# A hybrid decoder layer: norms of the next FFN tiles moved beside the up-projections, four residual buffers in the merge

**Profile.** The page is one execution under the profiler, slowest core; times in us unless marked ns, Lnnn a source line. Parts: engine busy times, 40 slices in busy tenths (PEclk is TensorE's granted clock), DMA queues, the critical chain, the costliest instruction groups (busy, mean ns, idle before and its releaser), DMA issues.

```text
span 2214.1 us, 38161 instructions; the slowest of 8 cores (2192.2 to 2214.1 us)
## 1 busy us (share of the span) xinstructions
PE 1882.6 (85%) x14125; PEld 1045.8 (47%) x14255; DVE 789.6 (36%) x1413; ACT 765.6 (35%) x1564; POOL 405.2 (18%) x460
## 2 busy tenths in 40 slices
PE   4979978999868799798889863979988999979998
PEld 2434454444424666566567642434433444634443
DVE  1123233242244464555646642223342232232311
ACT  1122233231255466465555520243451222222211
POOL 1000010010111322222232253222331010100101
PEclk9989988999989899899998975889999999989999
DMA  8952032026210000000031074740568320220201
GB/s 156 193 116 72 10 118 77 19 92 137 64 44 23 6 7 30 7 16 7 7 36 19 7 152 148 163 153 29 149 166 178 99 96 1 77 77 7 89 1 57
DMA packets 66012, 160.55 MB, mean 73 GB/s; under 512 B 15395, under 2 KB 33315, under 8 KB 60806
## 3 DMA queue, kind: packets, MB, share of 16 engines
q1 hardware_dynamic: 48886, 107.12, 15.0%
q0 software_dynamic: 16944, 50.97, 13.9%
HBM read 168.37 MB, written 42.65 MB: 95 GB/s over the span
## 4 chain that ended last, share of the span: by engine, by line
PE 70%; DVE 8%; issue 7%; ACT 6%; DMA 5%; POOL 2%; another core or an unknown queue 1%; DVEq 0%; SPq 0%; ACTq 0%; POOLq 0%
PE ps L516 15%; PE ps L519 15%; PE ps L536 13%; PE ps L955 5%; PE ps L605 5%; PE ps L962 2%; PE ps L988 2%; PE ps L764 2%; DVE acc L1412 1%; PE ps L794 1%; PE ps L769 1%; ACT P L1204 1%; DMA Xn<-x_p 1%; DVE nmax L1545 1%; DVE Sst L1567 1%
## 5 line engine op out<-in xcount | busy, mean ns | idle before, releaser
L516 PE MATMUL ps<-hT,wup 128*128 128x512 bf16 (+1 forms) x1727 | 370.1, 356 | 38.5 <-DVE hT L1300 21.8
L519 PE MATMUL ps<-hT,wup 128*128 128x512 bf16 (+1 forms) x1731 | 364.9, 352 | 1.7 <-issue 0.2
L536 PE MATMUL ps<-wdn,actT 128*128 128x512 bf16 x1466 | 329.2, 383 | 24.8 <-DMA wdn<-w_down 12.4
L1350 DVE TENSOR_TENSOR actT<-ps,sg 128x512 bf16<-128x512 f32 (+1 forms) x220 | 134.2, 611 | 536.7 <-PE ps L519 516.2
L1691 POOL TENSOR_TENSOR Xr<-Xr,tmp 128x1024 f32<-128x1024 f32 x51 | 119.6, 2345 | 1078.8 <-DVE tmp L1337 1038.8
L1055 ACT ACTIVATE sg<-ps 128x512 bf16<-128x512 f32 (+1 forms) x220 | 117.1, 533 | 506.1 <-PE ps L516 482.8
L516 PEld LDWEIGHTS ps<-hT,wup 128*128 128x128 bf16 x1760 | 162.5, 100 | 208.2 <-issue 49.5
L519 PEld LDWEIGHTS ps<-hT,wup 128*128 128x128 bf16 x1760 | 163.0, 100 | 173.5 <-issue 12.9
L536 PEld LDWEIGHTS ps<-wdn,actT 128*128 128x128 bf16 x1496 | 145.8, 99 | 201.0 <-issue 34.1
L605 PE MATMUL ps<-hB,wfm 128*128 128x512 bf16 (+1 forms) x840 | 184.9, 369 | 14.6 <-ACT acc L1102 5.9
L955 PE MATMUL ps<-hC,wgate 128*128 128x512 bf16 (+1 forms) x640 | 134.6, 355 | 16.5 <-DVE sga L1612 9.4
(11 more groups left out here) (255 smaller groups left out, 2444.9 us busy)
## 6 DMA issues: line engine op xcount, KB each, us to landing
wup<-w_up POOLq DMA_DIRECT2D x22, 1024.0 KB, 17.7
x_d<-Xr SPq DMA_DIRECT2D x34, 512.0 KB, 4.0
Xr<-x_d SPq DMA_DIRECT2D x34, 512.0 KB, 4.3
Xn<-x_d SPq DMA_DIRECT2D x17, 512.0 KB, 5.3
Xn<-x_p SPq DMA_DIRECT2D x16, 512.0 KB, 6.4
Xr<-x_p SPq DMA_DIRECT2D x16, 512.0 KB, 4.9
y_p<-Xr SPq DMA_DIRECT2D x16, 512.0 KB, 2.6
wdn<-w_down POOLq DMA_DIRECT2D x4, 1536.0 KB, 48.9
```

The source lines that it names most:

```text
L516: x = e.matmul(bank(k, b, T), lhsT=k.wup[:, j, 0, c, :], rhs=k.hT[:, c, 0:T], start=(c == 0), stop=(c == 7))
L519: x = e.matmul(bank(k, b + 1, T), lhsT=k.wup[:, j, 1, c, :], rhs=k.hT[:, c, 0:T], start=(c == 0), stop=(c == 7))
L536: x = e.matmul(bank(k, b + hh), lhsT=k.actT[:, j, i * 128:(i + 1) * 128], rhs=k.wdn[:, j, hh * 512:(hh + 1) * 512], start=(j == 0), stop=( ...
L1350: e.tensor_tensor(out=k.actT[:, j, 0:T], in0=bank(k, (i % 3) * 2 + 1, T), in1=k.sg[i % 2][:, 0:T], op=ALU.mult).then_inc(*S['actT'].by(w, ...
```

**Old kernel.**

| what | before |
|---|---|
| time, median of three (us) | 2213.97 |
| lowest to highest (us) | 2212.98 to 2351.89 |
| the profiled execution: its time / span of the slowest core (us) | 2215.59 / 2214.1 |
| spans of the eight cores (us) | 2192.2 to 2214.1 |
| granted TensorE clock, mean of a core, as a share of full speed | 0.924 to 0.930 |
| busy: TensorE / its weight loads | 1882.6 us (85%) / 1045.8 us (47%) |
| busy: VectorE / ScalarE / GpSimd | 789.6 (36%) / 765.6 (35%) / 405.2 us (18%) |
| chain that ended last: TensorE / VectorE / issue / ScalarE / DMA | 70 / 8 / 7 / 6 / 5% |
| DMA | 160.55 MB, mean 73 GB/s |

**Computes.**

```python
def rms_norm(x, w):
    xf = x.astype(jnp.float32)
    y = xf * lax.rsqrt(jnp.mean(xf * xf, axis=-1, keepdims=True) + EPS)
    return (y * w.astype(jnp.float32)).astype(x.dtype)

def swiglu_ffn(x, w_up, w_down):
    gate, up = jnp.split(x @ w_up, 2, axis=-1)
    return (jax.nn.silu(gate) * up) @ w_down

def decoder_layer(x, ...):
    x = x + 0.5 * rms_norm(swiglu_ffn(rms_norm(x, ffn1_norm_pre), ffn1_w_up, ffn1_w_down), ffn1_norm_post)
    m, nk, nv, nc, ns = parallel_mixers(rms_norm(x, mix_norm_pre), w_in, ...)
    x = x + rms_norm(m, mix_norm_post)
    x = x + 0.5 * rms_norm(swiglu_ffn(rms_norm(x, ffn2_norm_pre), ffn2_w_up, ffn2_w_down), ffn2_norm_post)
    return x, nk, nv, nc, ns
```

**Modification.** In the FFNs two of the next group's norms run on ScalarE and VectorE inside the up-projections (after blocks 8 and 11); their transposes follow the first half of the first tile's down projection, and the other tiles' norms and transposes follow in the next tiles. At the start all four first tiles are asked for before the small constants, two of them into the residual buffers. In the merge four residual buffers and two normed-output buffers replace two and one, SyncE asks for four residuals ahead, the load of a later merge group moves in SyncE's order, and the last four outputs use three bank pairs. The mixer transpose of the last FFN tile stands later in the mixer's plan. The diff, cut to its core:

```diff
@@ -25,6 +25,8 @@
 SAMPLE = 16
+NORM_AT = (8, 11)
 DOWN_PARTS = [(0, 6), (6, 12), (12, 17), (17, 22)]
@@ -125,6 +127,16 @@
     return [np.ascontiguousarray(a) for a in (cf, cb, cs)]
+def place(ph, n):
+    return n % 4 if ph == 1 else n % 2
+def normed(k, ph, n):
+    return k.tmps[n % 2] if ph == 1 else k.tmp[:, :]
@@ -315,10 +327,17 @@
         k.obC.append(r.put('obC%d' % i, [4, 4, 128], BF16))
+    k_end = r.at
+    k.Xs4 = [k.Xr[:, 0, :], k.Xr[:, 1, :]]
+    r = Region(nc, k_end, W + 135168)
+    for i in range(2):
+        k.Xs4.append(r.put('Xr%d' % (i + 2), [D], F32)[:, :])
     r = Region(nc, fence, end)
     k.mT = [r.put('mT%d' % i, [8, 512], BF16) for i in range(2)]
     k.sga = [r.put('sga%d' % i, [512], F32) for i in range(2)]
     k.sgb = [r.put('sgb%d' % i, [512], F32) for i in range(2)]
+    k.tmps = [k.tmp[:, :], r.put('tmp1', [D], F32)[:, :]]
...
@@ -363,13 +385,18 @@
-def next_tiles(groups, gi, i):
+def next_tiles(groups, gi):
     if gi + 1 >= len(groups):
         return []
-    n, m = len(groups[gi]), len(groups[gi + 1])
-    base = sum(len(g) for g in groups[:gi + 1])
-    return [base + j for j in range(m) if j * n // m == i]
+    base = first(groups, gi + 1)
+    return list(range(base, base + len(groups[gi + 1])))
+def normed_in(groups, gi, i):
+    rest = next_tiles(groups, gi)[2:]
+    return rest if len(groups[gi]) == 1 else rest[i:i + 1]
@@ -413,7 +440,7 @@
     plan = proj_units(0)
-    plan.insert(6, ('mtr',))
+    plan.insert(12, ('mtr',))
     parts = {}
@@ -479,14 +506,16 @@
-def pe_norm_transposes(q, k, w, places):
+def pe_norm_transposes(q, k, w, some, group):
     S = k.sig
-    for j, n in enumerate(places):
+    for n in some:
+        j = group.index(n)
         q.wait_ge(*S['hb'].at(w, n))
         if j == 0 and n > 0:
             q.wait_ge(*S['hT'].at(w, n - 1))
         if j >= 2:
-            q.wait_ge(*S['hT'].at(w, places[j - 2]))
+            q.wait_ge(*S['hT'].at(w, n - 2))
         pe_transpose(q, k, w, n, j % 2, k.hb[:, n % 2, :])
@@ -509,8 +538,8 @@
                 q.wait_ge(*S['post'].at(w, n0 - 1))
-            elif i == 2 and w == 2 and gi == 0:
-                q.wait_ge(*S['post'].at(1, 16))
+            elif i in (1, 2) and w == 2 and gi == 0:
+                q.wait_ge(*S['post'].at(1, 13 + i))
             b = (i % 3) * 2
@@ -527,8 +556,11 @@
                 q.wait_ge(*S['post'].at(w, n - 2))
+            elif i == 0 and w == 2 and gi == 0:
+                q.wait_ge(*S['post'].at(1, 16))
             elif i == 0 and w == 0 and gi > 0:
                 q.wait_ge(*S['hT'].at('m', n - 1))
+            nxt = next_tiles(FFN_GROUPS, gi)
             for hh in range(2):
@@ -536,7 +568,12 @@
                 x.then_inc(*S['out_mm'].by(w, n, hh))
-            pe_norm_transposes(q, k, w, next_tiles(FFN_GROUPS, gi, i))
+                if hh == 0 and i == 0:
+                    pe_norm_transposes(q, k, w, nxt[:2], nxt)
+                elif hh == 0:
+                    pe_norm_transposes(q, k, w, normed_in(FFN_GROUPS, gi, i - 1), nxt)
+            if nt == 1:
+                pe_norm_transposes(q, k, w, normed_in(FFN_GROUPS, gi, 0), nxt)
             if w == 0 and i >= 1:
@@ -966,11 +1003,15 @@
     q.wait_ge(*S['mm'].at(78))
-    pe_norm_transposes(q, k, 2, [0, 1])
-    pe_output(q, k, 4, 0, 6)
-    pe_norm_transposes(q, k, 2, [2, 3])
-    for i in range(1, 4):
-        pe_output(q, k, 4, i, 6 if i % 2 == 0 else 4)
+    pe_norm_transposes(q, k, 2, [0, 1], [0, 1, 2, 3])
+    for i in range(4):
+        pe_output(q, k, 4, i, LAST_OUT[i])
+        if i == 1:
+            pe_norm_transposes(q, k, 2, [2, 3], [0, 1, 2, 3])
+LAST_OUT = (6, 2, 4, 6)
@@ -978,11 +1019,12 @@
     q.wait_ge(*S['mT'].at(gi, 7))
-    if gi < 4 or i < 2:
-        if n > 0:
-            q.wait_ge(*S['post'].at(1, n - 1) if gi < 4 or i == 0 else S['mm'].at(79))
-    else:
-        q.wait_ge(*S['post'].at(1, n - 2))
+    if gi == 4 and i in (1, 2):
+        q.wait_ge(*S['mm'].at(79))
+    elif gi == 4 and i == 3:
+        q.wait_ge(*S['post'].at(1, n - 3))
+    elif n > 0:
+        q.wait_ge(*S['post'].at(1, n - 1))
     for hh in range(2):
...
@@ -1008,9 +1050,9 @@
     s = n % 2
-    q.wait_ge(*S['Xn_in%d' % s].at(w, n))
+    q.wait_ge(*norm_loaded(k, w, n))
     q.wait_ge(*S['sq'].so_far())
-    e.activation(out=k.sqj[:, :], in_=k.Xn[:, s, :], func=AF.Square, accum_out=k.ssq[:, s:s + 1]).then_inc(*S['sq'].by(w, n))
+    e.activation(out=k.sqj[:, :], in_=norm_source(k, w, n)[:, s, :], func=AF.Square, accum_out=k.ssq[:, s:s + 1]).then_inc(*S['sq'].by(w, n))
     q.wait_ge(*S['sq'].at(w, n))
@@ -1055,8 +1097,10 @@
                 act_mixer_norm(q, k, n0 - 1)
+            if i in (NORM_AT[0], NORM_AT[1]) and NORM_AT.index(i) < len(next_tiles(FFN_GROUPS, gi)):
+                act_norm(q, k, w, next_tiles(FFN_GROUPS, gi)[NORM_AT.index(i)])
         for i in range(nt):
-            for m in next_tiles(FFN_GROUPS, gi, i):
+            for m in normed_in(FFN_GROUPS, gi, i):
                 act_norm(q, k, w, m)
@@ -1239,10 +1283,10 @@
                 act_norm(q, k, 2, c8 // 2 - 2)
-    act_norm(q, k, 2, 2)
-    act_norm(q, k, 2, 3)
     for i in range(4):
-        act_post(q, k, 1, first(MERGE_GROUPS, 4) + i, 6 if i % 2 == 0 else 4)
+        if i < 2:
+            act_norm(q, k, 2, 2 + i)
+        act_post(q, k, 1, first(MERGE_GROUPS, 4) + i, LAST_OUT[i])
...
@@ -1331,10 +1375,10 @@
     q.wait_ge(*S['gpost_in'].at(ph))
-    if n > 0:
-        q.wait_ge(*S['x_add'].at(ph, n - 1))
+    if n >= (2 if ph == 1 else 1):
+        q.wait_ge(*S['x_add'].at(ph, n - (2 if ph == 1 else 1)))
     for hh in range(2):
-        x = e.scalar_tensor_tensor(out=k.tmp[:, hh * 512:(hh + 1) * 512], in0=bank(k, b + hh), scalar=k.r1[:, 0:1],
+        x = e.scalar_tensor_tensor(out=normed(k, ph, n)[:, hh * 512:(hh + 1) * 512], in0=bank(k, b + hh), scalar=k.r1[:, 0:1],
                                    in1=k.gpost[:, hh * 512:(hh + 1) * 512], op0=ALU.mult, op1=ALU.mult)
...
@@ -1353,19 +1398,20 @@
                 dve_mixer_evict(q, k, n0 - 1, 6)
+            if i in (NORM_AT[0] + 1, NORM_AT[1] + 1) and NORM_AT.index(i - 1) < len(nxt):
+                dve_hb(q, k, w, nxt[NORM_AT.index(i - 1)])
         for i in range(nt):
             n = n0 + i
-            new = next_tiles(FFN_GROUPS, gi, i)
-            m0 = first(FFN_GROUPS, gi + 1)
-            for m in new[:2]:
+            for m in nxt[:2] if i == 0 else normed_in(FFN_GROUPS, gi, i - 1):
+                dve_evict(q, k, w, m, nxt.index(m), nxt.index(m) % 2)
+            for m in normed_in(FFN_GROUPS, gi, i):
                 dve_hb(q, k, w, m)
+            if nt == 1:
+                for m in normed_in(FFN_GROUPS, gi, 0):
+                    dve_evict(q, k, w, m, nxt.index(m), nxt.index(m) % 2)
             if w == 0 and i >= 1:
                 dve_mixer_hb(q, k, n - 1)
             dve_post(q, k, w, n, 6 if i % 2 == 0 else 4)
-            for x, m in enumerate(new):
-                dve_evict(q, k, w, m, m - m0, x % 2)
-                if x + 2 < len(new):
-                    dve_hb(q, k, w, new[x + 2])
             if w == 0 and i >= 1:
@@ -1618,12 +1664,13 @@
         dve_evict(q, k, 2, m, m, m)
-        dve_hb(q, k, 2, m + 2)
-    dve_post(q, k, 1, 13, 6)
-    for m in range(2, 4):
-        dve_evict(q, k, 2, m, m, m % 2)
-    for i in range(1, 4):
-        dve_post(q, k, 1, first(MERGE_GROUPS, 4) + i, 6 if i % 2 == 0 else 4)
+    for i in range(4):
+        if i < 2:
+            dve_hb(q, k, 2, 2 + i)
+        dve_post(q, k, 1, first(MERGE_GROUPS, 4) + i, LAST_OUT[i])
+        if i == 1:
+            for m in range(2, 4):
+                dve_evict(q, k, 2, m, m, m % 2)
@@ -1685,10 +1732,10 @@
     e, S = q.e, k.sig
-    s = n % 2
+    s = place(ph, n)
     q.wait_ge(*S['Xr_in%d' % s].at(ph, n))
     q.wait_ge(*S['post'].at(ph, n))
-    e.tensor_tensor(out=k.Xr[:, s, :], in0=k.Xr[:, s, :], in1=k.tmp[:, :], op=ALU.add).then_inc(*S['x_add'].by(ph, n))
+    e.tensor_tensor(out=k.Xs4[s], in0=k.Xs4[s], in1=normed(k, ph, n), op=ALU.add).then_inc(*S['x_add'].by(ph, n))
@@ -1916,8 +1963,12 @@
     load_up(q, k, 2, 7)
-    for part in range(1, 4):
-        load_down(q, k, 2, part)
+    load_down(q, k, 2, 1)
+    load_down(q, k, 2, 2)
+    for n in (14, 15):
+        q.wait_ge(*S['x_out%d' % place(1, n)].at(1, n))
+    load_down(q, k, 2, 3)
@@ -1925,12 +1976,8 @@
     for n in range(2):
-        q.wait_ge(*S['Xn_in%d' % n].at(0, n))
-    load_up(q, k, 0, 0)
-    load_up(q, k, 0, 1)
-    for n in range(2, 4):
-        q.wait_ge(*S['Xn_in%d' % (n % 2)].at(0, n))
-    for pair in range(2, 11):
+        q.wait_ge(*norm_loaded(k, 0, n))
+    for pair in range(11):
         load_up(q, k, 0, pair)
@@ -1965,66 +2012,80 @@
     e, S = q.e, k.sig
-    s = n % 2
-    if n >= 2:
-        q.wait_ge(*S['x_out%d' % s].at(ph, n - 2))
+    s = place(ph, n)
+    back = 4 if ph == 1 else 2
+    if n >= back:
+        q.wait_ge(*S['x_out%d' % s].at(ph, n - back))
         if ph == 0:
```

(87 more changed lines are left out.)

**Predicted.** TensorE, 85% busy, was taken to bound the kernel, so only its idle and slow spells could pay. Terms 23 + 18 + 5 + 6 - 4 + 9 + 3 = 60 us, 56 taken off: 2158 us, range 2136 to 2184.

**After the run.** Change in run time: -1.2%.

| | before | after |
|---|---|---|
| time, median of three (us) | 2213.97 | 2187.37 (2187.2 to 2188.41) |
| ratio to before, 95% interval | | 0.9882 (0.9851 to 0.9912) |
| profiled execution: its time / span of the slowest core (us) | 2215.59 / 2214.1 | 2188.41 / 2186.9 |
| spans of the cores (us) | 2192.2 to 2214.1 | 2174.3 to 2186.9 |
| TensorE / VectorE / ScalarE / GpSimd busy (us) | 1882.6 / 789.6 / 765.6 / 405.2 | 1871.3 / 781.1 / 799.9 / 404.9 |

The account below looks back on a forecast made before the run.

Parts of the forecast that it names:

- forecast of 56 us: Whole kernel: terms sum to 60 us, 56 taken; 2158 us predicted, faster by over 2% given 0.70.
- Hand-overs between groups of four: FFN four-to-four hand-overs: removing the hT wait and slow matmuls gives 5 to 6.5 us, four times: 23 us.
- Hand-over after the single tile: FFN, after the single-tile group: about 10 us of waits and 3 us of slow matmuls each; counted 9 us twice, 18 us.
- taken off 4 us for that stall: Whole sum: 60 us lowered to 56 because some will be paid in new waits; norms may stall ScalarE's short group.
- Start: Kernel start: the 14.32 us wait for the third tile shrinks, weight transfer takes most back; 5 us gained.
- Merge: Merge: 6 us from an earlier hC load, 4 us lost on the last group's load, 9 us from the tmp wait.
- The load of the third group: Merge group after the first single tile: hC wait up to 5.3 us, load now asked for earlier; 6 us with clock.
- The load of the last group: Merge: this load now queues behind one more store and residual load; 4 us lost.
- The 9 us for the wait for tmp: Merge end: four residual buffers and spread banks remove most of the 10.4 us wait; later tile loads take some back.
- Moved mixer transpose: The mixer transpose, moved by the change: 3 us gained.
- an even 8 us over all eight hand-overs: FFN up-projections: ScalarE stops for late next-tile loads, 8 us of TensorE each; gain eaten, about 2222 us.

Follow-up runs that it names:

- another run: Against the changed kernel, only the single tile 16's group had its two norms put back after the last SiLU; 2191.07 us in the profiled execution.

**Why the forecast of 56 us was too large.**

A hand-over is the stretch in which one group's down projection ends and the next group's up-projections begin; the forecast was a sum of gains there, at the start and in the merge.

**Main cause.** One new wait gave nearly half of the gain back: without it the kernel ran some 49 us faster than before (0.978 of its time), with it 26.6. In the first group of FFN 2, ScalarE's program now has the norm of tile 4 behind the SiLU of block 8, and that tile's load was asked for only after the last store of the merge had landed (18.72 us) and then took 28.55 us itself beside the weights. ScalarE stood 25.10 us, TensorE used up its three pairs of PSUM banks and stood 19.4 us (18.3 to 20.1 us over the cores), and the next matmuls were slow (eight in 3.57 us against 1.89). The up-projection of that group grew from 80.3 to 99.6 us on the median core. Two independent single edits remove it: norms at blocks 18 and 20 (77.6 us, 0.9778 of the time before) or the load asked for ahead of the merge's last two stores (77.4 us, 0.9777). Either is worth about 23 us of the 29 us that the forecast was off.

**Hand-overs between groups of four (forecast 23 us, four of them): right.** TensorE's idle 4.07 us and the slow matmuls after it are gone. A down projection and the up-projection behind it took 125.5 us before and 119.7 after in FFN 1, 122.9 and 117.0 in FFN 2: 5.8 to 5.9 us each for the three that can be read off, so 23 to 24 us for four if the first of FFN 1, which lies in a stretch bound by weights, is worth as much.

**Hand-over after the single tile (forecast 9 us each): half right.** The down projection of tile 16 fell from 22.5 to 13.6 us and the next up-projection from 79.5 to 77.1 in FFN 2, 11 us in all; but the up-projection of tile 16 grew from 22.3 to 27.3 us, so 6.3 us are left, and 4.7 us in FFN 1. The forecast had taken off 4 us for that stall. With the two norms of this group alone moved behind the last SiLU, that up-projection took 22.7 us, which shows their price; but the stages behind it gave most of it back (116.5 us for all three against 118.0), so the norms' place in this group is worth little either way. ScalarE's timeline of such a group in FFN 1 shows what it is made of:

```profile
315.21 1.05 ACT L1055 ACTIVATE sqj<-Xn 128x1024 bf16<-128x1024 f32 x1
316.15 0.19 ACT L1055 ACTIVATION_READ_ACCUMULATOR sqj<-Xn 128x1 f32 x1
316.42 1.28 ACT L1059 ACT_TABLE_LOAD   x1
317.72 0.20 ACT L1059 ACTIVATE rstd<-ssq 128x1 f32<-128x1 f32 x1
317.94 1.28 ACT L1097 ACT_TABLE_LOAD   x1
319.23 0.45 ACT L1097 ACTIVATE sg<-ps 128x128 bf16<-128x128 f32 x2
```

From the square to the next SiLU 4.02 us pass, 2.56 of them in two table loads; a block of this group lasts 0.9 us, and TensorE can run three blocks ahead. In a group of four tiles a block lasts 3.45 us, and the same norm costs nothing once its tile is there. In FFN 1 the up-projection of the same group grew by 6.0 us, to 39.0 to 45.5 us over the cores; with the two norms behind the last SiLU it took 38.3 us, 2.8 us more than before. It also holds a wait for the mixer's norm of the previous tile (13.8 us on the slowest core), and that part was not taken apart. The Trainium skill, page "ScalarE: Activation LUTs", section "What ACT_TABLE_LOAD costs", gives about 1283 ns for a table load, and this trace agrees (1.28 us); it adds about 1380 ns of drain for each switch, and this trace shows none: 0.08 us lie between the readout before and the table load, 0.02 us between the load and the root.

**Start (forecast 5 us): right, for the reason given.** The first group of FFN 1 ended 8.7 us earlier (176.8 to 168.1 us on the median core), of which a hand-over as above takes some 4. It is bound by the weights: the DMA engines' busy share read 1.02 over the whole of its up-projection, and on the slowest cores the last down weights were asked for 21 us earlier than before but landed only 5 us earlier (128.6 instead of 133.7 us). The stall of 8.26 us that the change made in it cost nothing on the six cores that waited for those weights afterwards: with the norms moved later the waits grew by as much (17.6 and 18.2 us instead of 7.7 to 8.7 on cores that began alike). On the other two cores it did cost. The small constants, now asked for behind four tiles, landed there only at 29 us (13.5 to 17.3 us on the six, 9.4 to 10.8 us before), the first norm waited for them, the first matmul came at 41 us, no wait for weights was left to hide the stall, and the group ended at 173 us. With the norms moved later, cores that began at 39 to 42 us ended it at 165.9 to 169.4 us. The forecast had no term for the constants.

**Merge (forecast 6 - 4 + 9 = 11 us): right for the end on the slowest core, wrong for the rest.** From its first matmul to FFN 2's first it measured 278.1 us before and 278.4 after on the median core. The load of the third group came in time, as said, and its wait (2.9 to 6.1 us) went. The load of the last group then stood behind one more store and residual load, also as said, but it cost more than the 4 us forecast: with that one load asked for a tile earlier, the merge fell to 271.6 us, 6.8 us. New waits of 1.0 to 2.7 and 4.8 to 5.2 us for the norms of tiles 2 and 3, whose loads now come behind a store that must land first (3.09 us on the slowest core), took the rest; no run takes these apart. The 9 us for the wait for tmp had been read from the slowest core. That wait falls into FFN 2's first up-projection; it was 9.7 to 11.6 us on three of the eight cores and at most 3.2 us on the other five, and it went. With the main stall removed that up-projection took 77.6 us on every core, against 89.6 to 90.9 us before on those three and 78.4 to 80.7 us on the others. So the slowest core gained it, which fits that the time fell by 26.6 us and the median stage sums by only 21; but once these three cores are cured, the others set the time.

**Moved mixer transpose (forecast 3 us): fits, not shown.** The mixer became 2.4 us shorter (782.7 to 780.3), but no run changes this alone, and with nothing of the mixer changed another run had 778.0 us.

**The step that failed.** The sum had no term for the stall of FFN 2's first group; all it allowed for new waits was 4 us (60 summed, 56 forecast), where this one alone took some 23. The forecast did name the mechanism, ScalarE in order stopping inside the up-projections for a late tile, but as an even 8 us over all eight hand-overs, needed to lose the whole gain, and gave slower by over 2% a chance of 0.04. Read stage by stage the weight was elsewhere: of the groups that hand over to another, only the first of each FFN has weights in flight (DMA share 1.01 and 198 GB/s in the 41 us before the stall, 0.12 behind it), and in FFN 2 one tile's late load cost 19.3 us there, while the other hand-overs between groups of four whose stages can be read paid nothing. The trace of the kernel before already held the price. There SyncE asked for the same tile at 1698.38 us, also behind the merge's last stores:

```profile
1698.38 0.73 SPq L2011 DMA_DIRECT2D Xn<-x_d  x1
```

It landed 25.25 us later, 57 us after FFN 2's first matmul (1666.94 us), while nine blocks of 3.45 us take 31 us. So a norm behind block 8 would have waited some 26 us, an estimate from these three numbers that leaves out that kernel's wait for tmp, which the change removes; 25.10 us were measured. Two smaller terms were mis-sized: the hand-overs after the single tile gave 11 us instead of 18, and the late load of the merge cost 6.8 us instead of 4.

**What to carry to other kernels.**

Before a wait is moved into the program of an engine that feeds the critical one, look up when its data lands in each stage where it will stand, above all beside bulk weight loads; the median landing time (4.5 us here) says nothing there (28.55 us). A load that will be waited for in order belongs ahead of stores in the issuing queue, or its consumer late enough in the program. Where transfer bounds a stage, a stall inside it costs nothing as long as the transfer still ends last, and its removal gains nothing, so sum gains by stages that end at the same fence, and read them on all cores, not on the slowest alone.

**What was not expected of the hardware.**

A load of 512 KB of a tile (Xn from DRAM), which landed after 4.5 us at the median, took up to 34.4 us beside weight loads; a 512 KB store at the start of FFN 2 took 18.72 us against 3.9 us at the median. The kernel before had the same spread (a load of Xn took up to 35.6 us). The windows of the slowest core after the change (TensorE, weight load, VectorE, ScalarE, GpSimd busy, granted clock, DMA share, GB/s) show the traffic and what the stall does to the clock:

```profile
1649.00:1690.00 41.00, 40.84 (x189) 18.58 (x190) 10.51 (x15) 7.58 (x14) 7.34 (x7) 1.00 1.01 198
1690.00:1711.00 21.00, 1.56 (x7) 0.53 (x7) 0.98 (x3) 5.31 (x8) 0.00 (x0) 0.64 0.74 165
1711.00:1749.00 38.00, 37.08 (x157) 16.08 (x158) 9.36 (x15) 11.67 (x19) 0.00 (x0) 0.93 0.12 42
```

The granted clock is 1.00 (2.4 GHz) over the busy stretch. It averages 0.64 over the idle one, in whose last part, from 1700 us, and in the first eight matmuls behind it (3.57 us instead of 1.89) it is 0.50 (1.2 GHz); from 1717 us it is 1.00 again. The Trainium skill, page "DMA: Bandwidth & Descriptors", section "Queues, rings and completion order", says that each DMA engine takes turns between the queue rows that have work. If so, a later small load on another row shares with the bulk and does not wait for its end. After the change this can't be told, for the tile landed at 1705.0 us and the last weights at 1705.9; with its load asked for some 29 us earlier it landed at 1671.1 us, while the DMA engines' share stayed at 0.97 or more up to 1711 us, which agrees with taking turns.
